# Shuffling a convolution's input and output in 1 KB runs, by quarters, with the residual loads on another queue

## The edit

Three things change. ScalarE issues the loads of the residual rows, after the pool copies of the round, where SyncE issued them ahead of the shuffles. The shuffle of the conv output waits for one quarter of the swish at a time, and yT's first half is laid out phase, then (sub-quarter, token), so that each partition's piece is one run of 1 KB in place of four of 256 B; the output projection indexes accordingly. glT gets the halo's 8 columns beside the gated values, so that the shuffle into Z moves one run of 1088 B per partition; VectorE writes the halo there ahead of the first gated value of a block, where GpSimd wrote it into Z.

```diff
-        glT = alloc([128, 4, BT], BF16, o)
+        glT = alloc([128, 4, 4, 136], BF16, o)
...
-                e.wait_ge(*zhal.at(b))
...
-                mms(bk[:], [(yT[:, k, i * 128:(i + 1) * 128], w_out[:, k, hf * 512:(hf + 1) * 512]) for k in range(KD)]).then_inc(*m_wout.ev((b, g)))
+                mms(bk[:], [(yT[:, i, k * 128:(k + 1) * 128] if k < 4 else yT[:, k, i * 128:(i + 1) * 128], w_out[:, k, hf * 512:(hf + 1) * 512])
+                            for k in range(KD)]).then_inc(*m_wout.ev((b, g)))
...
+            def load_xr(b):
+
+                for i in range(4):
+                    if b:
+                        e.wait_ge(*d_st[i].at((b - 1, i)))
+                    e.dma_start(out=xr[:, i, :], in_=mix_rows(dx, b, i)).then_inc(*d_xr[i].ev((b, i), 16))
...
                     upool(it, g)
+                if it >= 2:
+                    load_xr(it - 2)
                 if it >= 1:
                     conv_sq(it - 1, 0)
...
                 normed("mem", i, xin[:, i, :])
+            load_xr(NB - 2)
             silu(NB - 2, 0)
...
             for h in range(4):
+                if h == 1:
+                    load_xr(NB - 1)
...
+            def halo(b):
+
+                if b:
+                    e.wait_ge(*d_Z[(b - 1) % 2].at(b - 1))
+                if b % BPS == 0:
+                    e.memset(glT[:, :, :, 0:8], 0.0).then_inc(*zhal.ev(b))
+                else:
+                    e.tensor_copy(glT[:, :, :, 0:8], glT[:, :, :, 128:136]).then_inc(*zhal.ev(b))
+                e.wait_ge(*zhal.at(b))
+
...
-                if b and c == 0:
-                    e.wait_ge(*d_Z[(b - 1) % 2].at(b - 1))
-                e.scalar_tensor_tensor(out=glT[:, c, :], in0=th[:, c % 2, :], scalar=1.0, in1=PB["val", b, c][:],
-                                       op0=ALU.add, op1=ALU.mult).then_inc(*glu.ev((b, c)))
+                if c == 0:
+                    halo(b)
+                e.scalar_tensor_tensor(out=glT[:, :, c, 8:136], in0=th[:, c % 2, :].rearrange("p (a m) -> p a m", a=4), scalar=1.0,
+                                       in1=PB["val", b, c][:].rearrange("p (a m) -> p a m", a=4), op0=ALU.add, op1=ALU.mult).then_inc(*glu.ev((b, c)))
...
-            def halo(b):
-                if b >= 2:
-                    e.wait_ge(*m_conv.at((b - 2, 3)))
-                if b % BPS == 0:
-                    e.memset(Z[:, b % 2, :, 0:8], 0.0).then_inc(*zhal.ev(b))
-                else:
-                    e.wait_ge(*d_Z[(b - 1) % 2].at(b - 1))
-                    e.tensor_copy(Z[:, b % 2, :, 0:8], Z[:, (b - 1) % 2, :, 128:136]).then_inc(*zhal.ev(b))
...
-                        e.dma_start(out=Z[p * 32:(p + 1) * 32, b % 2, q * 4:(q + 1) * 4, 8:136],
-                                    in_=glT[q * 32:(q + 1) * 32, :, p * 128:(p + 1) * 128]).then_inc(*d_Z[b % 2].ev(b, 16))
+                        e.dma_start(out=Z[p * 32:(p + 1) * 32, b % 2, q * 4:(q + 1) * 4, :].rearrange("c k m -> c (k m)"),
+                                    in_=glT[q * 32:(q + 1) * 32, p].rearrange("c k m -> c (k m)")).then_inc(*d_Z[b % 2].ev(b, 16))
...
             def shuffle_y(b):
-                e.wait_ge(*yln.at((b, 3)))
                 if b:
                     e.wait_ge(*m_wout.at((b - 1, 7)))
-                for p in range(4):
-                    for q in range(4):
-                        e.dma_start(out=yT[q * 32:(q + 1) * 32, 0:4, p * 128:(p + 1) * 128],
-                                    in_=ysl[p * 32:(p + 1) * 32, q * 4:(q + 1) * 4, :]).then_inc(*d_y.ev(b, 16))
+                for q in range(4):
+                    e.wait_ge(*yln.at((b, q)))
+                    for p in range(4):
+                        e.dma_start(out=yT[q * 32:(q + 1) * 32, p, :],
+                                    in_=ysl[p * 32:(p + 1) * 32, q * 4:(q + 1) * 4, :].rearrange("c k m -> c (k m)")).then_inc(*d_y.ev(b, 16))
...
                 if it >= 2:
-                    for i in range(4):
-                        if it >= 3:
-                            e.wait_ge(*d_st[i].at((it - 3, i)))
-                        e.dma_start(out=xr[:, i, :], in_=mix_rows(dx, it - 2, i)).then_inc(*d_xr[i].ev((it - 2, i), 16))
                     shuffle_y(it - 2)
```

More of the change, by code:

```diff
@@ L1081, in gpsimd @@
                         e.dma_start(out=wk[:, :, i * 512:(i + 1) * 512], in_=dw_k[:, :, i * 512:(i + 1) * 512]).then_inc(*d_wk[i].ev(0, 16))
-                halo(it)
                 tree(it)
@@ L1109, in shuffle_z @@
                     e.wait_ge(*m_conv.at((b - 2, 3)))
-                    e.wait_ge(*zhal.at(b - 1))
                 for p in range(4):
                     for q in range(4):
-                        e.dma_start(out=Z[p * 32:(p + 1) * 32, b % 2, q * 4:(q + 1) * 4, 8:136],
-                                    in_=glT[q * 32:(q + 1) * 32, :, p * 128:(p + 1) * 128]).then_inc(*d_Z[b % 2].ev(b, 16))
+                        e.dma_start(out=Z[p * 32:(p + 1) * 32, b % 2, q * 4:(q + 1) * 4, :].rearrange("c k m -> c (k m)"),
+                                    in_=glT[q * 32:(q + 1) * 32, p].rearrange("c k m -> c (k m)")).then_inc(*d_Z[b % 2].ev(b, 16))
             def shuffle_y(b):
-                e.wait_ge(*yln.at((b, 3)))
                 if b:
                     e.wait_ge(*m_wout.at((b - 1, 7)))
-                for p in range(4):
-                    for q in range(4):
-                        e.dma_start(out=yT[q * 32:(q + 1) * 32, 0:4, p * 128:(p + 1) * 128],
-                                    in_=ysl[p * 32:(p + 1) * 32, q * 4:(q + 1) * 4, :]).then_inc(*d_y.ev(b, 16))
+                for q in range(4):
[3 more added lines that the diff above has]
+                                    in_=ysl[p * 32:(p + 1) * 32, q * 4:(q + 1) * 4, :].rearrange("c k m -> c (k m)")).then_inc(*d_y.ev(b, 16))
             def load_wup(n):
```

## The program it belongs to

```python
h = rmsnorm(x, norm_mix_g)
u = h @ w_in                                   # 1024 -> 1536 columns
val, gate = split(u[..., :1024])
c = causal_depthwise_conv(val * sigmoid(gate), conv_dw_w, conv_dw_b)   # 512 channels, width 31
y_conv = silu(layernorm(c, conv_ln_g, conv_ln_b))
y_pool = pooling_mixer(u[..., 1024:])          # trailing means minus the token, group projections
x = x + concat(y_conv, y_pool) @ w_out
```

## The kernel as it stood

| what | before |
|---|---|
| time, median of 3 runs (lowest to highest) | 1775.86 us (1774.28 to 1780.36) |
| profiled execution: its time, its span on the slowest core | 1767.41 us, 1765.9 us |
| busy in the span: PE (matmul), DVE (VectorE), ACT (ScalarE), POOL (GpSimd) | 91%, 68%, 47%, 31% |
| DMA packets, of these under 512 B | 173926, 112352 |
| shuffle transfers, both kinds | 256 of 32 KB, median 4.7 us to landing |
| residual row and other loads from x on SyncE | 128 of 512 KB, median 6.4 us to landing |
| chain that ended last: PE, DMA, SyncE's queue (SPq) | 67%, 10%, 9% |

### Profiler output for the unedited kernel

How to read it: one execution, slowest core, us unless ns; L and a number is a source line. 1 busy time by engine, 2 the same in 40 slices (tenths; PEclk the granted TensorE clock), 3 DMA queues, 4 the chain that set the end, 5 groups by cost and what they waited for, 6 DMA issues and landing times.

```text
span 1765.9 us, 30309 instructions; the slowest of 8 cores (1734.0 to 1765.9 us)
## 1 busy us (share of the span) xinstructions
PE 1613.7 (91%) x8528; PEld 771.6 (44%) x8528; DVE 1193.2 (68%) x2341; ACT 834.0 (47%) x1695; POOL 551.7 (31%) x812
## 2 busy tenths in 40 slices
PE   4679899987767899998999999999999999999997
PEld 2345455444423444444444444444444444444433
DVE  4466566664734566776887867787777786787764
ACT  3354255432333666664655454454444544544431
POOL 5666654445000000000343333333323333333320
PEclk9899999998889999999999999999999999999999
DMA  7577788856674598995763555645646555554412
GB/s 176 111 156 156 180 197 198 181 142 128 138 165 166 163 197 184 213 223 146 266 199 114 155 163 154 208 140 160 189 146 183 170 153 173 158 161 135 142 66 77
DMA packets 173926, 288.30 MB, mean 163 GB/s; under 512 B 112352, under 2 KB 114528, under 8 KB 172896
## 3 DMA queue, kind: packets, MB, share of 16 engines
q1 hardware_dynamic: 162624, 236.41, 45.4%
q0 software_dynamic: 5952, 31.07, 11.6%
q10 hardware_dynamic: 5184, 18.88, 3.8%
HBM read 241.86 MB, written 61.87 MB: 172 GB/s over the span
## 4 chain that ended last, share of the span: by engine, by line
PE 67%; DMA 10%; SPq 9%; DVE 5%; issue 4%; ACT 4%; DVEq 0%; ACTq 0%; POOLq 0%; POOL 0%
PE pmb L269 66%; SPq L1122 6%; DMA t<-t 4%; DMA x<-t 4%; SPq L1113 3%; DMA t<-x 2%; ACT t L516 2%; ACT t L471 1%; DVE t L804 1%; PE pmb L317 0%; DVE t L701 0%; DVE t L675 0%; PE ptb L388 0%; DVE t L677 0%; DVE t L673 0%
## 5 line engine op out<-in xcount | busy, mean ns | idle before, releaser
L269 PE MATMUL pmb<-t,t 128*128 128x512 bf16 x6816 | 1514.4, 384 | 84.5 <-DMA t<-t 47.5
L269 PEld LDWEIGHTS pmb<-t,t 128*128 128x128 bf16 x6816 | 669.5, 99 | 901.4 <-issue 134.7
L804 DVE SCALAR_TENSOR_TENSOR t<-pmb,t,t 128x511 f32<-128x511 f32 x352 | 262.0, 744 | 103.6 <-POOL t L1017 80.8
L548 ACT ACTIVATE t<-pmb,t 128x512 f32<-128x512 f32 x352 | 275.1, 785 | 77.1 <-PE pmb L269 77.0
L1025 POOL TENSOR_TENSOR t<-t 128x512 bf16<-128x512 f32 x176 | 231.4, 1315 | 200.2 <-ACT t L554 146.8
L807 DVE SCALAR_TENSOR_TENSOR t<-pmb,t,t 128x510 f32<-128x510 f32 x352 | 263.4, 748 | 38.5 <-DVE t L804 2.3
L471 ACT ACTIVATE t<-t 128x1024 bf16<-128x1024 f32 x132 | 139.6, 1058 | 216.3 <-DVE t L766 161.6
L766 DVE TENSOR_TENSOR t<-pmb,t 128x512 f32<-128x512 f32 x192 | 130.1, 687 | 153.2 <-PE pmb L269 153.2
L1017 POOL TENSOR_TENSOR t<-t,t 128x2 f32<-128x2 f32 x264 | 68.4, 259 | 439.7 <-ACT t L548 375.6
L554 ACT ACTIVATE t<-t 128x512 f32<-128x512 f32 x176 | 110.7, 629 | 73.6 <-DVE t L807 73.4
L547 ACT COPY t<-pmb 128x2 f32<-128x2 f32 x264 | 41.7, 158 | 171.9 <-PE pmb L269 171.6
(11 more groups left out here) (84 smaller groups left out, 948.0 us busy)
## 6 DMA issues: line engine op xcount, KB each, us to landing
t<-wub SPq DMA_DIRECT2D x176, 512.0 KB, 4.6
t<-x SPq DMA_DIRECT2D x128, 512.0 KB, 6.4
x<-t SPq DMA_DIRECT2D x64, 512.0 KB, 5.0
t<-x ACTq DMA_DIRECT2D x32, 512.0 KB, 7.8
out<-t SPq DMA_DIRECT2D x32, 512.0 KB, 5.6
wub<-w_up POOLq DMA_DIRECT2D x22, 512.0 KB, 7.7
t<-t SPq DMA_DIRECT2D x256, 32.0 KB, 4.7
t<-w_down POOLq DMA_DIRECT2D x11, 512.0 KB, 8.5
```

Of the source, the lines that this page charges most:

```text
L269: ins = e.matmul(out, lhsT=l, rhs=r, start=(i == 0), stop=(i == n - 1))
L548: e.activation(out=aGV[n % NA][:, xi, :], in_=bk[:], func=AF.Identity, scale=vcol(V_FW + ch * 3 + 2), bias=vcol(V_FB + ch)).then_inc(*fa.e ...
L804: e.scalar_tensor_tensor(out=a[:, 1:512], in0=bk[:, 0:511], scalar=vcol(V_FW + ch * 3 + 1), in1=a[:, 1:512], op0=ALU.mult, op1=ALU.add).th ...
```

## Measured

The edit saved 1.0% of the run time.

The changed kernel took 1754.01 us (median of 4 runs, 1748.04 to 1760.50), against 1778.11 us for the kernel before beside it: a ratio of 0.9895, 95% interval 0.9856 to 0.9933. By the ratio it is faster by about 19 us, 1%, where 45 us were forecast, and its time lies a hair above the upper end of the stated range, 1754. (Medians here are over all runs, while the ratios leave out runs in which the cores of one die were slowed at a lower clock.) The profiled execution took 1748.04 us, with a span of 1746.5 us on its slowest core, core 4.

A forecast was written before the change was run, and what follows sets the result against it. TensorE bounds the mixing stage, held once per block by the conv output's shuffle. Savings of 29, 9 and 10 us make 48, less 3 of costs, net 45: 1775.9 to 1731 us, range 1712 to 1754.

The forecast's parts named there:

- the rounds: Mixing stage: nearly all round waits for the shuffle vanish, 29 of 32 us, plus 9 us of slowed matmuls.
- the tail: After the rounds: the last shuffle starts about 5 us sooner and finishes faster, saving 10 of a 15.5 us wait.
- The bound: Mixing stage: TensorE is the bound, held once per block by the conv output's shuffle; 47.5 us of waits with the tail.
- the idle time slows the matmuls behind it: Output projection after a wait: 56 matmuls need 14.07 us, not 12.25; five rounds times 1.8 us, 9 us.
- The step that failed: Residual loads to ScalarE: SyncE stops holding them ahead of the shuffle; cost with halo copy 0.4 us a round, 3 us.
- its other side: Residual loads land after the conv, VectorE stalls, waits reappear 3 us longer in seven rounds, near 1797 us; slower 0.04.
- three causes: Conv output's shuffle: issued 5.3 us sooner by quarters, 1 KB runs for 256 B, no residual loads ahead on SyncE.
- The base of the sum: Mixing stage and tail: 47.5 us of TensorE waits, eight in all, 15.5 us the longest, from which savings were counted.

## Review

### Why the prediction was wrong, and where it was right

**What happened.** The gain comes from issuing the shuffle of the conv output by quarters of the swish: that edit alone, on the kernel before, gave a ratio of 0.9895, and the changed kernel without it took 1781.1 us, no gain at all. About 16 us were given back by the move of the residual loads to ScalarE: with the loads of the rounds put back on SyncE and all else as changed, the kernel took 1738.3 us (ratio 0.9807) in place of 1754.0 (0.9895). The two intervals overlap a little (0.9741 to 0.9874, and 0.9856 to 0.9933), and the traces agree with the difference: VectorE's waits for residual rows, up to 21.5 us on a core, are gone from all eight cores, and the last of them ends its convs at 435 us, not 451. So of the 45 us forecast 19 came; 16 of the 26 that are missing were lost to the loads, and the rest lies with terms that were counted too high (the rounds and the tail, below).

**The bound was read rightly.** The prediction said that the shuffle holds TensorE once per round, and that these waits would nearly all vanish. In the rounds no core of the changed kernel shows one. It also said that the idle time slows the matmuls behind it. In the kernel before, 56 matmuls of the projection took 13.7 to 14.8 us after the five waits of more than 3 us in the profiled core's rounds, and in the changed kernel, on its slowest core, 12.25 us in every round. In the kernel before the granted clock was 0.93 to 0.97 from 200 to 400 us on core 7; with the rounds' loads put back it was 1.00 from 255 to 360 us on the slowest core, a stretch without a wait for the shuffle: that is, the upper of the two levels, 2.4 GHz, throughout.

**The step that failed: the residual loads.** The prediction counted their move to ScalarE among the helps (SyncE no longer holds them ahead of the shuffle) and priced it, together with the halo copy, at 0.4 us a round, 3 us in all. It cost about 16 us. The help was small: in the kernel before, the shuffle was issued within 0.2 us of the end of the swish, but for one round in which five cores lost 0.8 to 4.0 us. Once the shuffle goes by quarters, loads on SyncE do hold it in some rounds; with them put back, that left waits of up to 5.9 us in sum on a core. And the price is a collision, not an issue. On SyncE the four loads, 2 MB, went out ahead of the shuffle; on ScalarE they go out behind the next block's input loads, in the same 20 us as the shuffles. The move alone, on the kernel before, cost 55 us (1827.4 against 1772.5). TensorE's waits for the shuffle grew from 47.5 to 89.6 us on the slowest core and by 33 us on the mean of eight, where the mean span grew by 45 us. In the changed kernel the quarters put the shuffle ahead, so the loads are the ones to come late, and VectorE and then TensorE wait for them. On the slowest core TensorE's waits for VectorE were 10.6 us, and in three rounds the 72 matmuls behind took 17.8 to 18.2 us in place of 15.70, 7 us more; together that is about what putting the loads back gained at the end of the convs (451.0 to 435.4 us). The prediction named this very mechanism as its other side, gave 4% to it, and treated it as all or nothing; it came true in part, on five of eight cores.

The Trainium skill, "DMA: Bandwidth & Descriptors", section "Queues, rings and completion order", says that each transfer engine takes turns between the queue rows that have work for it, packet by packet, and that SyncE and ScalarE each own a row on the same 16 engines. The collision agrees with that: another queue did not keep the loads out of the shuffle's way, and with the move alone the shuffle landed 15.5 us after its last issue on average, in place of 7.6.

**Which half paid.** The prediction put three causes side by side. The runs of 1 KB alone, with the loads on SyncE and the shuffle awaiting the whole swish, gave 0.9971, nothing that can be measured: from the first issue to the projection 22.5 us against 22.8. The quarters alone gave 0.9895, both together, with all residual loads on SyncE, 0.9847. By core, TensorE waited 4.3 to 9.8 us for the shuffle in the rounds with the quarters alone, 9.6 to 29.3 us with the runs alone, and 16.7 to 30.4 us before. The prediction leaned on the right numbers here (issue 5.3 us sooner, waits of 5 to 6 us), but did not see that the two causes are not of one size.

The Trainium skill, "DMA: Bandwidth & Descriptors", section "Why small descriptors are slow (HBM only)", says that transfers inside SBUF do not suffer the penalty of small pieces. With the runs alone the trace agrees: 0.9971. Where the loads collide with the shuffle, the measurement points the other way: with the whole swish awaited and the loads on ScalarE, the kernel took 1827.4 us with the short runs and 1781.1 us with the long ones. (These two also differ in the halo's place and in the order of the 16 transfers.)

**The tail was mis-sized.** The prediction counted 10 us of the tail's long wait of 15.5. From the last conv matmul to the first transpose of the attention stage the slowest cores took 133.6 us before (core 7) and 129.0 us after (core 4), and the mean of eight cores went from 130.6 to 127.8 us: 3 to 5 us. The last shuffle's wait fell from 15.5 to 9.7 us, and ScalarE, issuing the last residual loads in the middle of its evictions, held TensorE up for 3.5 us of that.

**The base of the sum.** All waits were taken from the slowest core of one execution. For its rounds the prediction counted 29 us of waits and 9 us of slowed matmuls, 38 in all. With the loads put back, the end of the convs moved by 35 us on that core (458.6 to 423.5), but by 22.9 us on the mean of eight cores, and by 24.5 us on the core that ends them last, core 4 (459.9 to 435.4). In the kernel before, the eight cores waited 16.7 to 30.4 us in the rounds, 22.5 on average; core 7 had 28.8. The slowest core changes from one execution to the next: in the four of the changed kernel it was core 4, 4, 2 and 1.

Open: the move changed both the queue of the loads and their moment, about 20 us later. No run had ScalarE issue them at the earlier moment, so which of the two does the harm is not shown. Why the loads land late on five cores and hardly on the other three was not tried either.

### What to carry to other kernels

Before moving a transfer to an idle engine's queue, look at what is in flight in the window where it will now be issued: here the move took the loads out of SyncE's order and into the shuffle's time, and in each kernel one of the two landed late. When a transfer gates TensorE, start it by the parts of its producer as they come; this was worth more here than fewer, longer pieces. Where a change bundles several edits, price each by itself, and take the waits to be saved from all cores.

### What was not expected of the hardware

- A shuffle of 0.5 MB inside SBUF took 22.8 us from first issue to use in 256 B pieces, and 22.5 us in 1 KB pieces, with the residual loads issued ahead of it (20.9 and 20.8 us on average over the rounds of all cores in which TensorE waited).
- Four loads of 512 KB issued next to it, on another queue, moved its landing from 7.6 to 15.5 us after the last issue on average with the short pieces (25 us at worst), and from 7.3 to 9.0 us with the long ones.
